# The two weight sums of each Strassen pair added by GpSimd instead of VectorE

### What is the reference?

```python
def squared_relu_mlp(h, w_up, w_down):            # hidden 4096, two layers
    u = jax.nn.relu(h @ w_up)
    return (u * u) @ w_down

def swiglu_ffn(x, g, w_gate, w_up, w_down):       # hidden 2816, two layers
    h = rms_norm_2(x, g)
    return (jax.nn.silu(h @ w_gate) * (h @ w_up)) @ w_down
```

### What was edited?

The functions `third_form` and `fourth_form` move from the VectorE program to the GpSimd program, where both run right after the issue of the pair's adding transfer, for every pair. They gain waits on VectorE's splits of the previous pair (`f_lo`), which read the same `form_sum`, and on the earlier sum. Of the hunks that take the calls out of VectorE's program, those of the MLP's loop and end and of the feed-forward's entry are shown; the feed-forward's loop and end lose theirs in the same way.

```diff
@@ -1937,17 +1937,6 @@
                 nc.vector.tensor_tensor(form_lo[form_slot(v)], form_of(q, p), form_hi[form_slot(v)].bitcast(F32),
                                         ALU.subtract).then_inc(flag("f_lo"), 1)

-            def third_form(q):
-
-                dve.wait_ge(sig(f"added_{q % 2}"), 16 * (q // 2 + 1))
-                dve.wait_ge(*upto(f"a_in_{q % 2}", 16 * (q // 2 + 1)))
-                nc.vector.tensor_tensor(form_sum[:, 0], forms[q % 2][:, 3], forms[q % 2][:, 0], ALU.add).then_inc(flag("f_sum"), 1)
-
-            def fourth_form(q):
-
-                dve.wait_ge(*upto("f_sum", 2 * q + 1))
-                nc.vector.tensor_tensor(form_sum[:, 1], forms[q % 2][:, 1], form_sum[:, 0], ALU.add).then_inc(flag("f_sum"), 1)
-
             def product_of(q, p):

                 dve.wait_ge(*upto("f_mm", UNIT_AT[q, p] + 1))
...
@@ -2001,12 +1990,8 @@
                         first_sum(layer, before[0])
                     if before[1] == 3:
                         third_sum(before[0])
-                    if p == 4 and q + 1 < (layer + 1) * UP_PAIRS:
-                        third_form(q + 1)
                     if v + 2 < end:
                         form_low(v + 2)
-                    if p == 3 and q + 1 < (layer + 1) * UP_PAIRS:
-                        fourth_form(q + 1)
                     if p == 4 and q > qs[0]:
                         up_low(layer, q - 1, 0)
                     if p == 7 and q > qs[0] + 1:
...
@@ -2045,8 +2027,6 @@
                         x_forms_low(norm, c + 1)
                     if c < 2:
                         x_forms(norm, c + 2)
-                third_form(layer * UP_PAIRS)
-                fourth_form(layer * UP_PAIRS)
                 form_low(UNIT_FROM[layer])
                 form_low(UNIT_FROM[layer] + 1)
                 n = first + UP_DENSE
...
@@ -2212,13 +2185,11 @@
                         x_gate_forms(layer, 2)
                     if c == 3:
                         x_gate_forms_low(layer, 3)
-                        third_form(PAIR_FROM[layer])
                         for i in range(3):
                             form_low(v + i)
                         for i in range(3):
                             x_normed_low(layer, i)
                         form_low(v + 3)
-                        fourth_form(PAIR_FROM[layer])
                     dve.wait_ge(sig("ul_done"), CHUNKS_FROM[layer] + c)
                     scaled(n + 1, u[:, 0])
                     if c == 0:
...
@@ -2791,10 +2762,28 @@
                 nc.gpsimd.dma_start(forms[q % 2][:, 2:4].rearrange("p a f -> p (a f)"), stream[up_block_at(q) + 1],
                                     accum_op=ALU.add).then_inc(sig(f"added_{q % 2}"), 16)

+            def third_form(q):
+
+                pool.wait_ge(sig(f"added_{q % 2}"), 16 * (q // 2 + 1))
+                pool.wait_ge(*upto(f"a_in_{q % 2}", 16 * (q // 2 + 1)))
+                if in_layer(q):
+                    pool.wait_ge(*upto("f_lo", UNIT_AT[q - 1, 6] + 1))
+                    pool.wait_ge(*upto("f_sum", 2 * q))
+                nc.gpsimd.tensor_tensor(form_sum[:, 0], forms[q % 2][:, 3], forms[q % 2][:, 0], ALU.add).then_inc(flag("f_sum"), 1)
+
+            def fourth_form(q):
+
+                pool.wait_ge(*upto("f_sum", 2 * q + 1))
+                if in_layer(q):
+                    pool.wait_ge(*upto("f_lo", UNIT_AT[q - 1, 4] + 1))
+                nc.gpsimd.tensor_tensor(form_sum[:, 1], forms[q % 2][:, 1], form_sum[:, 0], ALU.add).then_inc(flag("f_sum"), 1)
+
             def add_layer(layer):

                 for q in range(PAIR_FROM[layer], PAIR_FROM[layer + 1]):
                     add_forms(q)
+                    third_form(q)
+                    fourth_form(q)

             for k in range(len(NORMS)):
                 if k in (N_MIX1, N_FFN1, N_MIX):
```

More of the change, by code:

```diff
@@ L2026, in up_pairs @@
                 up_low(layer, q, 1)
-                if more:
-                    fourth_form(q + 1)
             def mlp(first, chunks_before, norm, next_norm):
@@ L2115, in gate_pairs @@
                         up_first_sum(before[0])
-                    if p == 4 and q + 1 < PAIR_FROM[layer + 1]:
-                        third_form(q + 1)
                     if v + 2 < end and v + 2 > UNIT_FROM[layer] + 3:
                         form_low(v + 2)
-                    if p == 3 and q + 1 < PAIR_FROM[layer + 1]:
-                        fourth_form(q + 1)
                     if p == 6 and q > qs[0]:
```

### What did one profiled run look like?

How to read it: one execution, slowest core, us unless ns; L and a number is a source line. 1 busy time by engine, 2 the same in 40 slices (tenths; PEclk the granted TensorE clock), 3 DMA queues, 4 the chain that set the end, 5 groups by cost and what they waited for, 6 DMA issues and landing times.

```text
span 2406.2 us, 35737 instructions
## 1 busy us (share of the span) xinstructions
PE 2393.8 (99%) x13500; PEld 2063.6 (86%) x13500; DVE 1627.7 (68%) x2386; ACT 1157.2 (48%) x1837; POOL 155.1 (6%) x151
## 2 busy tenths in 40 slices
PE   9999999999999999999999999999999999999999
PEld 7777898998888888889998889998787778899998
DVE  6777765666656645756666977676968846867664
ACT  3565544554343443535645535454465453544443
POOL 2001000001000000100003000002000001000000
PEclk9999999999999999999999999999999999999999
DMA  4112443533222222444541555552222222455552
GB/s 141 66 66 70 149 149 108 155 106 105 97 79 81 77 79 96 142 133 137 149 132 62 153 153 167 141 158 86 79 71 71 71 70 97 149 158 166 141 154 83
DMA packets 108194, 273.50 MB, mean 114 GB/s; under 512 B 15120, under 2 KB 33808, under 8 KB 107920
## 3 DMA queue, kind: packets, MB, share of 16 engines
q1 hardware_dynamic: 95024, 237.97, 29.2%
q0 software_dynamic: 8640, 31.46, 7.7%
q10 hardware_dynamic: 4384, 2.10, 0.3%
HBM read 269.40 MB, written 2.10 MB: 113 GB/s over the span
## 4 chain that ended last, share of the span: by engine, by line
PE 92%; DVE 4%; issue 2%; ACT 1%; DMA 1%; POOL 1%; SPq 0%; ACTq 0%; DVEq 0%; POOLq 0%
PE ps L2835 29%; PE ps L3134 16%; PE ps L2840 14%; PE ps L3138 8%; PE ps L3147 6%; PE ps L3212 4%; PE ps L3513 2%; PE ps L2904 2%; PE ps L2888 2%; PE ps L3255 1%; PE ps L3039 1%; PE ps L3015 1%; PE ps L2992 1%; PE ps L3242 1%; DMA forms<-in_stream 1%
## 5 line engine op out<-in xcount | busy, mean ns | idle before, releaser
L836 ACT ACTIVATE w_hi<-raw 128x1024 fp32r<-128x1024 f32 x286 | 303.0, 1060 | 765.3 <-PE ps L2840 586.5
L1686 DVE TENSOR_TENSOR w_lo<-raw,w_hi 128x1024 fp32r<-128x1024 f32 x286 | 352.3, 1232 | 112.4 <-ACT w_hi L836 112.0
L2835 PE MATMUL ps<-x_hi,w_hi 128*128 128x512 f32 x848 | 337.2, 398 | 0.3 <-ACT w_hi L836 0.3
L2835 PE MATMUL ps<-x_lo,w_hi 128*128 128x512 f32 x848 | 330.6, 390 | 0.0
L2835 PE MATMUL ps<-u_hi,w_hi 128*128 128x512 f32 x642 | 250.5, 390 | 0.5 <-DVE h L1839 0.5
L2835 PE MATMUL ps<-u_lo,w_hi 128*128 128x512 f32 x642 | 249.9, 389 | 0.0
L3134 PE MATMUL ps<-xs_hi,ring 128*128 128x256 f32 x960 | 240.8, 283 | 1.1 <-ACT second_copy L1046 1.1
L3134 PE MATMUL ps<-xs_lo,ring 128*128 128x256 f32 x960 | 240.7, 283 | 0.0
L1039 ACT ACTIVATE ring<-forms 128x512 fp32r<-128x512 f32 x300 | 187.8, 629 | 92.5 <-PE ps L3138 90.7
L2840 PE MATMUL ps<-x_hi,w_lo 128*128 128x512 f32 x848 | 209.5, 389 | 0.0
L2835 PEld LDWEIGHTS ps<-x_hi,w_hi 128*128 128x128 f32 x848 | 159.3, 188 | 40.4 <-issue 5.8
(11 more groups left out here) (476 smaller groups left out, 4598.6 us busy)
## 6 DMA issues: line engine op xcount, KB each, us to landing
raw<-in_stream SPq DMA_DIRECT2D x293, 512.0 KB, 3.6
forms<-in_stream SPq DMA_DIRECT2D x180, 256.0 KB, 4.3
forms<-in_stream SPq DMA_DIRECT2D x60, 512.0 KB, 4.7
forms<-in_stream POOLq DMA_DIRECT2D x60, 512.0 KB, 5.7
x_tok<-in_x SPq DMA_DIRECT2D x4, 512.0 KB, 7.2
out_x<-xn ACTq DMA_DIRECT2D x7, 256.0 KB, 2.3
tab_ret<-in_tables_ret SPq DMA_DIRECT2D x1, 1536.0 KB, 6.3
raw<-in_stream SPq DMA_DIRECT2D x3, 256.0 KB, 3.2
```

What stands on the lines that cost most here:

```text
L836: nc.scalar.activation(w_hi[:, slot(n)], raw[:, slot(n)], ACT.Copy).then_inc(hi_done, 1)
L1686: nc.vector.tensor_tensor(w_lo[:, slot(n)], raw[:, slot(n)], w_hi[:, slot(n)].bitcast(F32), ALU.subtract).then_inc(lo_done, 1)
L2835: nc.tensor.matmul(ps[:, gemm_bank(n)], w_hi[:, s, k], x(k), start=(k == 0 and i == 0), stop=False)
```

### How long did it take before?

| | |
|---|---|
| time, median of 3 runs | 2407.51 us (2407.11 to 2408.11) |
| profiled execution | 2407.99 us, span 2406.2 us |
| TensorE busy | 2393.8 us (99%), granted clock full in every slice |
| VectorE busy | 1627.7 us (68%) |
| ScalarE busy | 1157.2 us (48%) |
| GpSimd busy | 155.1 us (6%) |
| VectorE third sum (L1944), 60 times | 41.1 us, 685 ns each |
| VectorE fourth sum (L1949), 60 times | 41.1 us, 685 ns each |
| GpSimd's adding transfers (L2791), 60 | 5.1 / 5.7 / 8.8 us from issue to landing (min, median, max) |
| two of their issues in a feed-forward layer | at 1473.44 us and 1482.15 us |

### What did the forecast say?

TensorE was taken to bound the pairs at 10.08 us each; at most 1.7 us of 2407.5 could be won, and collisions costing 2.2 us against 1.2 given back per pair would mostly be absorbed. Forecast 2408.5 us, range 2404 to 2419.

### What happened to the run time?

About level: a run takes 0.16% more time than it did.

The kernel with the sums on GpSimd takes 2411.25 us (median of 20 runs, 2410.35 to 2413.54) beside 2407.57 us before (median of 20). The ratio is 1.0016, interval 1.0009 to 1.0022: 3.7 us slower, small but clear of the noise, and within the 0.2% that was forecast as most likely. The span of the profiled execution grew by 3.3 us, from 2406.2 to 2409.5 us.

The account below looks back on a forecast made before the run.

Parts of the forecast that it names:

- No change expected: Whole kernel: TensorE sets the pace, a pair being seven products of 1.44 us in 10.08; within 0.2%, chance 0.71.
- the loss at 1 us: Whole kernel: 2408.5 us forecast beside 2407.5 before, with most of the collision cost absorbed by VectorE's waits and splits' lead.
- bounded the gain at 1.7 us: Pair code: TensorE's two longest waits, 1.1 and 0.6 us in the whole kernel, are all that can be won.
- GpSimd and VectorE exclude each other: Beside a GpSimd add, a VectorE operation took 1.86 us instead of the usual 0.75, about 1.1 us lost.
- the 2.2 that the prediction allowed for two sums: Each pair: two GpSimd adds could take 2.2 us from VectorE, while the moved sums give back 1.2.
- Most of the collision falls into VectorE's waits and the lead of its splits: Pairs: most of the collision cost should vanish in VectorE's waits and its splits' lead of two products.
- its bad case: All 60 pairs: VectorE's product copies come late, TensorE stalls 0.3 us each, 18 us, hence 2425 us; slower 0.25.
- The transfers fit between the sums, barely: GpSimd in a pair: transfer lands after 5.7 us, two 1.28 us adds end near 1481.8, next issue was at 1482.15.

### Why was the prediction right, and what was mis-sized?

**No change expected, because TensorE sets the pace in the pairs and waits for nothing there: right.** The kernel went from 2407.57 to 2411.25 us, 0.16% slower (0.09% to 0.22%), inside 2404 to 2419. It came near the border of what was called no change, 0.2%; since the prediction had sized the loss at 1 us, that it stayed inside is in part luck. A feed-forward pair lasted 10.08 us in the change as before. With the two sums cut to eight columns, so that VectorE was spared them and nothing collided, the kernel took 2406.86 us beside 2407.3: the freed time won nothing that can be measured. The prediction had bounded the gain at 1.7 us, TensorE's two longest waits in the code of the pairs; nothing of them went away. TensorE waited 1.1 us for ScalarE's second copies as before, and 0.8 instead of 0.6 us for `x_lo`.

**GpSimd and VectorE exclude each other, at about 1.1 us a collision: right, and it is the main cause of the 3.7 us.** VectorE's operations of 0.68 to 0.75 us took up to 1.8 us beside a sum, and where one of them came before a copy that TensorE needs, TensorE waited. VectorE lost 120 sums and became only 7.8 us less busy; with GpSimd's sums cut to eight columns, in the same places and behind the same waits, it became 75 us less busy, no split took over 0.71 us, and the 3.7 us were gone. So the collisions cost VectorE 67 us in 60 pairs. That is 1.1 us a pair, half of the 2.2 that the prediction allowed for two sums: 1.1 us is the price of a full collision, and in others GpSimd waited (its fourth sum took 1.60 us in the median where 1.28 is its time alone). The Trainium skill, SBUF — State Buffer, section "Who interferes with whom", says that an instruction of VectorE with two SBUF inputs contends with one of GpSimd that reads SBUF, that the lock on the ports they share is exclusive, and that the order of issue decides who is blocked. The trace agrees: `x_even` took 1.79 us beside a sum and 0.75 us in the kernel before. A copy out of PSUM took its usual 0.41 us at 1388.30, while a sum was under way from 1387.92 to 1389.52; its last 1.28 us, its time alone, begin at 1388.24:

```profile
1387.92 1.60 POOL L2779 TENSOR_TENSOR form_sum<-forms,form_sum 128x512 f32<-128x512 f32 x1 [1.29 <-DVE ring_b L1937]
```

**Most of the collision falls into VectorE's waits and the lead of its splits: right in the steady pairs, and the step that was mis-sized elsewhere.** The prediction put 1 us on the loss, and for its bad case 0.3 us in each of 60 pairs. It came in neither form but at single places where VectorE has no slack. Entering the second feed-forward layer, the two sums of the first pair held up `x_even` and `u_lo`, the copy that empties a PSUM bank came late, TensorE waited 1.3 us for it and 0.5 us more for a weight split behind the same delay on ScalarE. In the third pair of each feed-forward layer, where VectorE also splits a weight block for the next stage, the copy of the seventh product came late and TensorE lost 0.5 to 0.6 us. This is VectorE's timeline in the first of these pairs, in the kernel before:

```profile
1384.89 0.69 DVE L1937 TENSOR_TENSOR ring<-forms,ring 128x512 fp32r<-128x512 f32 x1
...
1386.70 0.42 DVE L2077 COPY last_copy<-ps 128x256 f32<-128x256 f32 x1
```

and in the change:

```profile
1384.24 1.22 DVE L1686 TENSOR_TENSOR w_lo<-raw,w_hi 128x1024 fp32r<-128x1024 f32 x1
1385.39 1.78 DVE L1937 TENSOR_TENSOR ring<-forms,ring 128x512 fp32r<-128x512 f32 x1
1387.10 0.68 DVE L1937 TENSOR_TENSOR ring_b<-form_sum,ring 128x512 fp32r<-128x512 f32 x1
1387.70 0.68 DVE L2079 TENSOR_TENSOR u_lo<-u_act,u_hi 128x512 fp32r<-128x512 f32 x1
1388.30 0.41 DVE L2057 COPY last_copy<-ps 128x256 f32<-128x256 f32 x1
```

and TensorE's first matmul behind that copy:

```profile
1388.86 0.36 PE L3123 MATMUL ps<-x_hi,ring 128*128 128x256 f32 x1 [0.57 <-DVE last_copy L2057]
```

From 1384.24 on VectorE has no gap to absorb the 1.1 us, and had none in the kernel before, while the steady pair has 0.75 us before that copy. Putting the sums of just these four pairs (the first and third of each feed-forward layer) on GpSimd, with those of the other 56 left on VectorE, cost 2.8 us; the sums of the MLP layers alone cost 0.6 us, not distinguishable from zero. Looking only at a steady pair hid this: the stretches at the entry of the layer had to be read too.

**The transfers fit between the sums, barely: right in outcome, with a term mis-sized.** The prediction had the adding transfer land after 5.7 us and two sums of 1.28 us follow. The median landing rose from 5.7 to 7.1 us, and in the steady pairs GpSimd issues the next transfer right behind the fourth sum (1475.09, one period later 1485.21) with no time to spare. From issue to issue that is 10.1 us: 7.1 until the transfer lands and 3.0 for the two sums. TensorE never waited for it. ScalarE did wait for the third sum, 19.0 us in all, so not every sum came before it was needed; in the kernel before it had waited 23.9 us for it. What a longer loop costs was shown by holding each transfer back until VectorE, which kept the sums, had made those of the pair before: the transfer then took 8.8 us to land, the loop 12.0 us and the kernel 2446.04 us. What made the landing longer wasn't settled; it was 6.6 us with sums of eight columns too.

### What carries over to other kernels?

Before moving an elementwise sum from VectorE to GpSimd, look at what VectorE does meanwhile. Here that was mostly operations that read two tensors from SBUF, and VectorE got back 7.8 us of busy time, where it got back 75 with sums too short to collide. The Trainium skill, Perfetto Trace Analysis, section "Optimizing Scalar/DVE Operations", warns that offloading between these two might not help, and this case agrees with it. Judge such a move at the stretch where VectorE has the least slack, the entry of a layer or a pair with extra work, not in the steady loop: four of 60 pairs carried 2.8 us.

### What was not expected of the hardware?

That a loop through one DMA queue of GpSimd could matter this much: holding each adding transfer until VectorE's sums of the pair before were done, without moving any sum, cost 38.7 us, ten times the change. And that GpSimd's own rows include its waiting: the same sum shows 1.28 us when free and 2.25 us when it started behind VectorE's operations. At the same place a sum of eight columns, 0.19 us in the median, showed 0.92 us. So a longer row of GpSimd can be a collision in which VectorE came first.
